# Attention scores: the second product of each split score as two 64-row matmuls, keys of odd blocks stored low over high

## The chip, the cores and the metric

The kernel runs on one core of a Trainium2 chip. The metric is the time of one execution on the device, in microseconds. One of the executions is profiled, and all rows below are from that one.

## The reference, cut to what matters

The kernel computes one layer of a hybrid backbone: adaLN modulation, a pooling mixer beside differential attention with six heads, an output projection, and a mixture of 16 experts. What the change touches is the attention of the 2048 sample tokens. Each head has two query and two key vectors of 64 numbers per token; the keys are 256 cached ones and the 2048 of the sample:

```python
s = jnp.einsum('bqhnd,bkhnd->bnhqk', q, k).astype(jnp.float32) * (1.0 / math.sqrt(HEAD_DIM))
a = jax.nn.softmax(s, axis=-1)
a = a[:, 0] - lam * a[:, 1]
return jnp.einsum('bhqk,bkhv->bqhv', a.astype(v.dtype), v)
```

## The kernel before

Four stages run one after another: the heads (projections and attention, up to about 1874 us in the trace), the output projection, the choice of tokens by experts, and the experts. Only the heads are touched.

The heads run in steps. A step belongs to a head h and a block i of 128 tokens (16 sample blocks and one of the prompt), and it does work of three kinds at once: the **front** is scores, maximum and exponentials of block i of head h-1; the **back** is the weighted sum of values for the block before it; and **qkv/kq** is projection, normalisation and rotation of block i of head h. h = 0 only projects, h = 1 to 5 do all three, and h = 6 has no projection left and does half of a modulation product in its place (`modulation_half`, L843). So 96 steps have scores of a sample block: 80 with h = 1 to 5, 16 with h = 6. Most of a head's steps run in a hardware loop.

Each engine has its own program, written by hand as functions per step, and waits for the others by semaphores; `Event` counts what each step adds to one. On TensorE (`body` in its block) a step is: `scores(s, 0)`, `attention_back`, `scores(s, 1)`, first half of `project`, `turn_kq`, second half of `project`. In `scores`, c is the first or second of the two softmaxes of differential attention. The 2304 keys are taken in two groups, of 1024 and of 1280 columns, since one score row fills five banks of PSUM, and both c use the same banks: c = 1 waits for the exponentials of c = 0 (`exp_done`). `turn` transposes the mixed weights of the block before in groups of 2, 4, 4, 4 and 4 blocks of keys, and `weighted` multiplies them by values; the first `turn` stands between the two parts of the second group of scores.

To keep precision, queries and keys are split into a rounded high part and a low rest, and both halves are laid over the 128 rows of the array: the keys as high over low, the queries once as high over low and once as low over high. So a score tile is two matmuls of 128 rows that accumulate (`half`), and gives the sum of all four products of parts. `split_kq` (ScalarE) writes the high parts into `parts`, `low_kq` (GpSimd) the low ones, `turn_kq` (TensorE) transposes them, and `copy_kq` (VectorE) puts the transposed keys at their place in `kT`. `past_low` does the same for the cached keys, once per head.

Of the kernel before, what the change touches and what calls it, by code (L numbers as in the profile page):

```python
# [21 lines left out]
F32R = mybir.dt.float32r  # L22
BF16 = mybir.dt.bfloat16
U32 = mybir.dt.uint32
ALU = mybir.AluOpType
# [130 lines left out]
def stage_heads(nc, g, io, outs):  # L156
# [7 lines left out]
    with ExitStack() as ctx:  # L164
# [34 lines left out]
        rot = sb("rot", [P, 4, HD])  # L199
        parts = sb("parts", [P, 4, 3, HD])  # L200
        past = sb("past", [P, NPAST, 2, HD])
        past_parts = sb("past_parts", [P, NPAST, 2, 2, HD])
# [31 lines left out]
        c_raw = sb("c_raw", [P, 2, KD])  # L234
        cT = sb("cT", [P, KD, 2])
        scT = sb("scT", [P, KD, 2])
        ss = sb("ss", [P, NT])
        ms = sb("ms", [P, NT])
        rinv = sb("rinv", [P, NT])
        inv_w = sb("inv_w", [P, 2])  # L240
        edge = sb("edge", [P, 2, 2, PAD])
        pscale = sb("pscale", [P, 2])
# [21 lines left out]
        w_blk = ep  # L264
        p_tok = kTp_lent.rearrange("p (a n) -> p a n", a=2)
        picker = past_parts[:].rearrange("p a b l d -> p (a b l d)")[0:2, 0:2 * P].rearrange("p (b n) -> p b n", b=2)
# [62 lines left out]
        qkn_done, cos_done, rot_done, lo_done = (event(n, on_kq(1)) for n in ("qkn_done", "cos_done", "rot_done", "qk_lo"))  # L329
        sin_done, hi_done, kq_ready, kq_copied = (event(n, on_kq(2)) for n in ("sin_done", "qk_hi", "kq_ready", "kq_copied"))  # L330
# [9 lines left out]
        block = ctx.enter_context(nc.Block())  # L340

# [37 lines left out]
        def _(sp):  # L379
# [110 lines left out]
            sp.dma_start(inv_w[:], io["pool_inv_width"]).then_inc(small_in, 16)  # L490
            sp.dma_start(edge[:], io["pool_edge"]).then_inc(small_in, 16)
            with nc.allow_non_contiguous_dma(reason="256 small constants"):
                sp.dma_start(pscale[:], io["pool_scale"][0].rearrange("(k p) -> p k", p=P)).then_inc(small_in, 16)
# [108 lines left out]
        def _(pe):  # L602
            def scores(s, c):
                head = s.h - 1
                if c == 0:
                    if s.front == "sample":
                        qT_in[s.par].wait(pe, s, 16)
                    else:
                        kq_copied.wait(pe, s)
                    if s.zero:  # L610
                        kq_copied.wait(pe, s)
                        pe.wait_ge(past_copied, s.h)
                        qk_copied.wait(pe, s)
                        v_copied.wait(pe, s)
                for n, (lo, hi) in enumerate(groups_of(s.front)):

                    if c == 1 and s.front == "sample":
                        exp_done.wait(pe, s, n + 1)
                    elif s.front == "sample" and not s.zero:
                        exp_done.wait(pe, s, n - 1)  # L620
                    else:
                        exp_done.wait(pe, s)
                    stationary = qT[:, s.par] if s.front == "sample" else qTp[:, head % 2]
                    at = lo if s.front == "sample" else 1024 * c
                    parts_of = [(lo, min(lo + 1024, hi)), (min(lo + 1024, hi), hi)]
                    for first, last in parts_of:
                        if first == last:
                            continue
                        if first > lo and c == 0 and s.back == "sample":
                            turn(s, 0)  # L630
                        for half in range(2):
                            lhs = stationary[:, (2 * c + half) * P:(2 * c + half + 1) * P]
                            for x in range(first, last, 512):
                                y = min(x + 512, last)
                                keys = kT[:, head % 2, c, x:y] if s.front == "sample" else kTp[:, head % 2, c, :]
                                mm = nc.tensor.matmul(ps_s[:, at + x - lo:at + y - lo], lhs, keys, start=(half == 0),  # L636
                                                      stop=(half == 1))
                    mm.then_inc(s_ready.sem, 1)
# [17 lines left out]
            def weighted(s, n):  # L656

                head = s.h - 1 if s.back == "sample" else s.h - 2
                blocks = TGROUPS[n] if s.back == "sample" else [0]
                if n < ACT_COPIES:  # L660
                    aT_act.wait(pe, s, n + 1)
                else:
                    aT_dve.wait(pe, s, n - ACT_COPIES + 1)
                if n == 0:
                    qk_copied.wait(pe, s)
                    v_copied.wait(pe, s)
                    mod2_done.wait(pe, s)
                    o_done.wait(pe, s)
                for m, b in enumerate(blocks):
                    vals = v[:, head % 2, b, :] if s.back == "sample" else vp[:, head % 2, :]  # L670
# [40 lines left out]
            def turn_past(s, turned):  # L711
                pe.wait_ge(past_hi, s.h + 1)
                pe.wait_ge(past_lo, s.h + 1)
                kq_copied.wait(pe, turned)
                o_lo.wait(pe, s)
                aT_dve.wait(pe, s, dve_copies(s))
                aT_act.wait(pe, s, act_copies(s))
                for t in range(NPAST):
                    for c in range(2):
                        mm = nc.tensor.transpose(ps_t[:, 0, (NPAST * c + t) * P:(NPAST * c + t + 1) * P],  # L720
                                                 past_parts[:, t, c].rearrange("p l d -> p (l d)"), g.ident[:])
                mm.then_inc(past_ready, 1)
                pe.wait_ge(past_copied, s.h + 1)

            def turn_kq(s):
# [8 lines left out]
                for c in range(2):  # L734
                    for half in range(2):
                        mm = nc.tensor.transpose(ps_t[:, 1, (2 * c + half) * P:(2 * c + half + 1) * P],
                                                 parts[:, c, half:half + 2, :].rearrange("p l d -> p (l d)"),
                                                 g.ident[:])
# [148 lines left out]
        def _(act):  # L887
# [38 lines left out]
            def split_kq(s):  # L926
                rot_done.wait(act, s, 1)
                kq_ready.wait(act, s)
                nc.scalar.copy(parts[:, :, 0, :].bitcast(F32R), rot[:]).then_inc(hi_done.sem, 1)
                nc.scalar.copy(parts[:, 0:2, 2, :].bitcast(F32R), rot[:, 0:2, :]).then_inc(hi_done.sem, 1)  # L930

            def split_past(s):
                act.wait_ge(past_in, 32 * (s.h + 1))
                if s.h:
                    act.wait_ge(past_ready, s.h)
                nc.scalar.copy(past_parts[:, :, :, 0, :].bitcast(F32R), past[:]).then_inc(past_hi, 1)
# [115 lines left out]
            nc.scalar.activation(scT[:], cT[:], ACT.Silu).then_inc(c_silu, 1)  # L1052
# [19 lines left out]
        def _(pool):  # L1072
# [5 lines left out]
            def rotate(s):  # L1078
# [5 lines left out]
                else:  # L1084
                    tab_in[s.prev_par].wait(pool, s, 0)
                t = tab[:, s.prev_par]
# [10 lines left out]
                hi_done.wait(pool, s)  # L1097
                lo_done.wait(pool, s)
                if not s.zero and s.h:
                    pool.wait_ge(ctx_saved, 32 * s.h)  # L1100
                nc.gpsimd.tensor_tensor(rot[:], cosp[:], sinp[:], ALU.add).then_inc(rot_done.sem, 1)

            def low_kq(s):
# [3 lines left out]
                nc.gpsimd.tensor_tensor(parts[:, :, 1, :].bitcast(F32R), rot[:], parts[:, :, 0, :],  # L1107
# [45 lines left out]
        def _(dve):  # L1153
# [51 lines left out]
            def past_low(s):  # L1205
                dve.wait_ge(past_hi, s.h + 1)
                nc.vector.tensor_tensor(past_parts[:, :, :, 1, :].bitcast(F32R), past[:],
                                        past_parts[:, :, :, 0, :], ALU.subtract).then_inc(past_lo, 1)
                dve.wait_ge(past_ready, s.h + 1)
                nc.vector.tensor_copy(kT[:, s.h % 2, :, 0:PAST], ps_t[:, 0, :].rearrange("p (c n) -> p c n", c=2)  # L1210
                                      ).then_inc(past_copied, 1)

            def copy_kq(s):
# [3 lines left out]
                else:  # L1217
                    qT_saved[s.par].wait(dve, s)
                    qdst = qT_out[:, s.par, :]
                    kdst = kT[:, s.h % 2, :, bass.ds(PAST + P * (s.i - 1), P)]  # L1220
# [231 lines left out]
            nc.vector.tensor_copy(cT[:], c_raw[:].rearrange("p b k -> p k b")).then_inc(c_packed, 1)  # L1452
# [893 lines left out]
```

## Time and profile before

| what | value |
|---|---|
| median of three runs | 3627.33 us (3627.05 to 3629.14) |
| profiled execution, its own time | 3625.62 us |
| span in its trace | 3623.9 us |
| mean granted TensorE clock | 0.957 of full |

The span runs from the first to the last instruction of the trace; the execution's own time has 1.7 us around it. The profiled execution is 1.7 us below the median. PE in the rows is TensorE's matmuls, PEld its weight loads, each matmul having one; DVE is VectorE, ACT ScalarE, POOL GpSimd. Matmuls overlap: a row's duration is longer than the distance from one start to the next, and it is this distance that the engine can't go below.

### The profile page before, as it was taken

How to read it: one execution, taken by the hardware profiler on the slowest of the kernel's cores; microseconds unless marked ns; L12 is line 12 of the kernel's file. 1: busy time of each engine (PE TensorE's matmuls, PEld its weight loads, DVE VectorE, ACT ScalarE, POOL GpSimd, SP SyncE). 2: the span in 40 equal slices, each digit the busy share in tenths (PEclk: the TensorE clock that was granted, in tenths of full speed). 3: DMA queues.
4: the chain of work that ended last, by engine and by line, in shares of the span. 5: the costliest groups of instructions: out<-in, count | busy, mean ns of one | idle time of the engine just before them, and what ended most of it. 6: DMA issues, size and time to landing. Idle time of an engine off the chain costs nothing. (4 is left out here: it accounts for less than half of the span.)

```text
span 3623.9 us, 69749 instructions
## 1 busy us (share of the span) xinstructions
PE 3329.2 (92%) x23563; PEld 3036.2 (84%) x23563; DVE 2312.6 (64%) x3952; ACT 1626.5 (45%) x3581; POOL 639.8 (18%) x864
## 2 busy tenths in 40 slices
PE   7979999999999999999966992799999999999997
PEld 3868988988989989986645872699999999999997
DVE  3877877878878878877753444455555555555553
ACT  2435666656656656654431110344433444443442
POOL 0532222232332232220000000010001101000001
PEclk8989999999999999999988995799999999999998
DMA  6644335435434344432225540555555666555553
GB/s 212 229 170 148 118 103 168 129 104 159 128 124 145 119 132 123 130 121 83 93 70 190 197 162 25 174 178 182 178 175 177 186 187 187 187 175 181 180 176 83
DMA packets 357239, 542.43 MB, mean 150 GB/s; under 512 B 26104, under 2 KB 280568, under 8 KB 341882
## 3 DMA queue, kind: packets, MB, share of 16 engines
q1 hardware_dynamic: 346880, 505.26, 42.7%
q0 software_dynamic: 10240, 35.66, 4.5%
q8 instruction: 65, 1.06, 0.1%
q14 instruction: 54, 0.44, 0.0%
HBM read 439.11 MB, written 101.74 MB: 149 GB/s over the span
## 5 line engine op out<-in xcount | busy, mean ns | idle before, releaser
L2066 PE MATMUL ps_gu<-xT,e_w 128*128 128x272 f32 x6144 | 788.7, 290 | 5.8 <-DVE xT L2213 5.6
L2066 PEld LDWEIGHTS ps_gu<-xT,e_w 128*128 128x128 f32 x6144 | 779.1, 189 | 9.6 <-issue 9.4
L2208 DVE TENSOR_TENSOR e_w<-e_raw,e_w 128x2048 fp32r<-128x2048 f32 x192 | 439.9, 2291 | 336.3 <-ACT e_w L2133 317.9
L1181 DVE TENSOR_REDUCE mx<-ps_s 128x1 f32<-128x1024 f32 (+2 forms) x396 | 520.1, 1320 | 77.6 <-PE ps_s L636 77.6
L907 ACT ACTIVATE e<-ps_s,negm 128x1024 f32<-128x1024 f32 (+1 forms) x384 | 465.6, 1218 | 228.4 <-DVE negm L1189 228.4
L636 PE MATMUL ps_s<-kT,qT 128*128 128x512 f32 (+1 forms) x1920 | 472.6, 386 | 28.4 <-ACT e L907 16.8
L672 PE MATMUL ps_m<-v,aT 128*128 128x128 f32 x3456 | 477.3, 280 | 2.9
L672 PEld LDWEIGHTS ps_m<-v,aT 128*128 128x128 f32 x3456 | 424.0, 192 | 31.9 <-issue 16.2
L636 PEld LDWEIGHTS ps_s<-kT,qT 128*128 128x128 f32 x1920 | 350.5, 193 | 95.3 <-ACT e L907 17.2
L2085 PE MATMUL ps_gu<-hid,e_w 128*128 128x272 f32 x3072 | 417.4, 292 | 0.0
L2133 ACT CAST e_w<-e_raw 128x2048 fp32r<-128x2048 f32 x192 | 365.5, 1903 | 94.7 <-DMA e_raw<-w_gate 91.8
L706 PE MATMUL ps_m<-w,hT 128*128 128x384 f32 x2040 | 395.2, 342 | 3.6 <-DVE o L1236 1.8
L2085 PEld LDWEIGHTS ps_gu<-hid,e_w 128*128 128x128 f32 x3072 | 392.9, 188 | 2.1
L706 PEld LDWEIGHTS ps_m<-w,hT 128*128 128x128 f32 x2040 | 352.5, 190 | 4.4 <-issue 4.4
L895 ACT COPY aT<-ps_t 128x512 f32<-128x512 f32 (+2 forms) x390 | 205.8, 528 | 239.6 <-PE ps_t L653 239.1
L1174 DVE SCALAR_TENSOR_TENSOR e<-e,coef 128x512 f32<-128x512 f32 (+1 forms) x480 | 308.8, 693 | 3.4
L653 PE MATMUL ps_t<-ident,e 128*128 128x128 f32 x1728 | 272.7, 276 | 21.2 <-DVE e L1174 18.2
L653 PEld LDWEIGHTS ps_t<-ident,e 128*128 128x128 f32 x1728 | 201.0, 141 | 50.9 <-DVE e L1174 33.3
L1642 PE MATMUL ps_y<-wo,cat_o 128*128 128x512 f32 x816 | 196.5, 397 | 48.1 <-DMA w_router_sb<-w_router 47.6
L1642 PEld LDWEIGHTS ps_y<-wo,cat_o 128*128 128x128 f32 x816 | 152.7, 190 | 79.4 <-DMA w_router_sb<-w_router 47.9
L1076 POOL TENSOR_TENSOR r<-ms,nhalf 128x4 f32<-128x4 f32 x102 | 110.5, 1084 | 494.0 <-ACT ms L919 494.0
L2150 ACT CAST hid<-e_h 128x544 fp32r<-128x544 f32 x64 | 41.5, 648 | 316.6 <-DVE e_h L2246 316.6
(233 smaller groups left out, 3563.8 us busy)
## 6 DMA issues: line engine op xcount, KB each, us to landing
hT<-hT_d SPq DMA_DIRECT2D x85, 1024.0 KB, 5.6
e_raw<-w_gate SPq DMA_DIRECT2D x64, 1024.0 KB, 5.2
e_raw<-w_up SPq DMA_DIRECT2D x64, 1024.0 KB, 5.3
e_raw<-w_down SPq DMA_DIRECT2D x64, 1024.0 KB, 7.5
qT_d<-qT_out SPq DMA_DIRECT2D x96, 256.0 KB, 5.6
qT<-qT_d SPq DMA_DIRECT2D x96, 256.0 KB, 2.8
tab<-tabs_d SPq DMA_DIRECT2D x85, 256.0 KB, 2.7
hT_d<-hT SPq DMA_DIRECT2D x17, 1024.0 KB, 4.1
```

What stands on the lines that cost most here:

```text
L636: mm = nc.tensor.matmul(ps_s[:, at + x - lo:at + y - lo], lhs, keys, start=(half == 0), stop=(half == 1))
L653: mm = nc.tensor.transpose(ps_t[:, n % 2, m * P:m * P + P], src[:, b * P:b * P + P], g.ident[:])
L672: mm = nc.tensor.matmul(ps_m[:, 0:P], aT[:, n % 2, m * P:m * P + P], vals, start=(b == 0), stop=(b == last))
L706: mm = nc.tensor.matmul(projected(s), hT[:, s.par, a, k, :], w[:, s.h % 2, b, k, :], start=(k == 0 and a + b == 0), stop=(k == KD - 1 and ...
L907: nc.scalar.activation(out, src, ACT.Exp, bias=negm[:, s.par, c:c + 1], scale=HD ** -0.5, accum_out=acc).then_inc(exp_done.sem, 1)
L1174: nc.vector.scalar_tensor_tensor(a, b, coef[:], a, ALU.mult, ALU.add).then_inc(mixed.sem, 1)
L1181: nc.vector.tensor_reduce(mx[:, c, n:n + 1], ps_s[:, at:at + hi - lo], AX, ALU.max).then_inc(mx_part.sem, 1)
L1642: mm = nc.tensor.matmul(ps_y[:, par, half, :], cat[:, par, k, a, :], w[:, b, k, 512 * half:512 * half + 512], start=(k == 0 and a + b == 0 ...
L2066: mm = nc.tensor.matmul(ps_gu[:, 2 * (s % 2) + f, 0:SLOTS], w_view(s, a)[:, k, f * P:f * P + P], xT[:, b, k, :], start=(k == 0 and a + b = ...
L2085: mm = nc.tensor.matmul(ps_gu[:, 2 * (d % 2) + f, 0:SLOTS], w_view(s, a)[:, k, f * P:f * P + P], hid[:, b, k, :], start=(k == 0 and a + b ...
L2133: nc.scalar.copy(w[:, s % RING, 0, :], raw[:, s % RAW, :]).then_inc(w_hi, 1)
L2208: nc.vector.tensor_tensor(w[:, s % RING, 1, :], raw[:, s % RAW, :], w[:, s % RING, 0, :].bitcast(F32), ALU.subtract).then_inc(w_lo, 1)
```

## The change

The queries are laid out otherwise: once high over high, once low over low. The keys of every second block of 128 (odd ones, and of the cached keys the second 128) are stored low over high, in the second half of `kT`; the values are read in the same new order (`block_of`). The first product of a score tile, high queries against both parts of the keys, stays a matmul of 128 rows and 512 columns. The second product, low queries against high keys, now has 64 rows: for one tile of 512 keys it uses rows 0 to 63 of the array, for the other rows 64 to 127. The product of the two low parts is no longer formed. The last 256 columns of the second group keep two full products each, as four matmuls of 128 columns in place of two of 256.

To write the parts so, ScalarE's second copy covers the keys too, GpSimd's `low_kq` is two operations in place of one, `turn_kq` waits for the second of them before it transposes the keys, and `rotate` adds in place (`rot` is now `cosp`), its waits standing ahead of the first multiplication. Small constants move into space of other tiles, without new waits.

```diff
-        rot = sb("rot", [P, 4, HD])
-        parts = sb("parts", [P, 4, 3, HD])
+        rot = cosp
+
+        parts_flat = sb("parts", [P, 26 * HD])
+        parts = parts_flat[:, 0:16 * HD].rearrange("p (j l d) -> p j l d", j=4, l=4)
+        outer_hi = parts_flat[:, 0:22 * HD].rearrange("p (x m d) -> p x m d", x=2, d=HD)[:, :, 0:8:4, :]
...
+        HALF = KEYS // 2
+
+        def key_column(s):
...
+            return P * at + (HALF if swapped(s) else 0)
+
+        def swapped(s):
+            return not s.zero and s.par == 0
...
-                    stationary = qT[:, s.par] if s.front == "sample" else qTp[:, head % 2]
-                    at = lo if s.front == "sample" else 1024 * c
-                    parts_of = [(lo, min(lo + 1024, hi)), (min(lo + 1024, hi), hi)]
-                    for first, last in parts_of:
-                        if first == last:
-                            continue
-                        if first > lo and c == 0 and s.back == "sample":
-                            turn(s, 0)
+                    if s.front == "sample":
+                        keys = kT[:, head % 2, c]
+                        both = [qT[:, s.par, (2 * c + m) * P:(2 * c + m + 1) * P] for m in range(2)]
+                        pair = ((lo, lo // 2), (lo + 512, HALF + lo // 2))
+                        for at, x in pair:
+                            nc.tensor.matmul(ps_s[:, at:at + 512], both[0], keys[:, x:x + 512], start=True, stop=False)
+
+
+                        for m, (at, x) in enumerate(pair):
+                            r = slice(HD * m, HD * m + HD)
+                            mm = nc.tensor.matmul(ps_s[:, at:at + 512], both[1][r], keys[r, x:x + 512], start=False, stop=True)
+                        if hi - lo > 1024:
+                            if c == 0 and s.back == "sample":
+                                turn(s, 0)
+                            for m in range(2):
+                                at, x = lo + 1024 + P * m, HALF * m + lo // 2 + 512
+                                for half in range(2):
+                                    mm = nc.tensor.matmul(ps_s[:, at:at + P], both[half], keys[:, x:x + P],
+                                                          start=(half == 0), stop=(half == 1))
...
+                lo_done.wait(pe, s, 2)
                 for c in range(2):
                     mm = nc.tensor.transpose(ps_t[:, 0, c * P:c * P + P],
-                                             parts[:, 2 + c, 0:2, :].rearrange("p l d -> p (l d)"), g.ident[:])
...
-                nc.scalar.copy(parts[:, 0:2, 2, :].bitcast(F32R), rot[:, 0:2, :]).then_inc(hi_done.sem, 1)
+                nc.scalar.copy(outer_hi.bitcast(F32R), rot[:].rearrange("p (x c) d -> p x c d", x=2)).then_inc(hi_done.sem, 1)
...
-                nc.gpsimd.tensor_tensor(parts[:, :, 1, :].bitcast(F32R), rot[:], parts[:, :, 0, :],
+                nc.gpsimd.tensor_tensor(parts[:, 0:2, 2:4, :].bitcast(F32R),
+                                        rot[:, 0:2, :].rearrange("p c (o d) -> p c o d", o=1).broadcast_to([P, 2, 2, HD]),
+                                        parts[:, 0:2, 1:2, :].broadcast_to([P, 2, 2, HD]),
+                                        ALU.subtract).then_inc(lo_done.sem, 1)
+                nc.gpsimd.tensor_tensor(parts[:, 2:4, 2, :].bitcast(F32R), rot[:, 2:4, :], parts[:, 2:4, 1, :],
                                         ALU.subtract).then_inc(lo_done.sem, 1)
```

On TensorE, from the scores of c = 0 to the first weighted sum of one step, there stand before (ps_s holds scores, ps_t transposes, ps_m weighted sums):

```order
L636 MATMUL ps_s<-kT,qT 128x512 x8
L653 MATMUL ps_t<-ident,e 128x128 x2
L636 MATMUL ps_s<-kT,qT 128x256 x2
L653 MATMUL ps_t<-ident,e 128x128 x4
L672 MATMUL ps_m<-v,aT 128x128 x2
```

and at the same place now:

```order
L653 MATMUL ps_s<-kT,qT 128x512 x2
L658 MATMUL ps_s<-kT,qT 128x512 x2
L653 MATMUL ps_s<-kT,qT 128x512 x2
L658 MATMUL ps_s<-kT,qT 128x512 x2
L687 MATMUL ps_t<-ident,e 128x128 x2
L665 MATMUL ps_s<-kT,qT 128x128 x4
L687 MATMUL ps_t<-ident,e 128x128 x4
L706 MATMUL ps_m<-v,aT 128x128 x2
```

No work moved past other work: of eight matmuls of 512 columns, the two pairs at L658 are those that now use 64 rows (the built program gives them a tile of 64 by 128, at row 0 and at row 64; all others here have the whole array), and two of 256 columns became four of 128. The same holds for c = 1.

On GpSimd, the stretch of a step from the rotation to the low parts was

```order
L1087 TENSOR_TENSOR cosp<-qkn,tab 128x256
L1093 TENSOR_TENSOR sinp<-qkn,tab 128x8x16 x2
L134 REGISTER_ALU
L1101 TENSOR_TENSOR rot<-cosp,sinp 128x256
L134 REGISTER_ALU
L1130 TENSOR_TENSOR orr<-oms,nhalf 128x1
L134 REGISTER_ALU
L1107 TENSOR_TENSOR parts<-rot,parts 128x4x64
```

and is now

```order
L1133 TENSOR_TENSOR sinp<-qkn,tab 128x8x16 x2
L134 REGISTER_ALU
L1137 TENSOR_TENSOR cosp<-cosp,sinp 128x256
L134 REGISTER_ALU x2
L1170 TENSOR_TENSOR orr<-oms,nhalf 128x1
L134 REGISTER_ALU
L1143 TENSOR_TENSOR parts<-cosp,parts 128x2x128
L1147 TENSOR_TENSOR parts<-cosp,parts 128x2x64
```

The low parts are written by two operations, the first for the queries (each twice), the second for the keys.

## Rows read from the trace of the kernel before

**Rows 1.** The page: span; two groups (line, shapes, count | busy us, mean ns).
```profile
span 3623.9 us, 69749 instructions
...
L2066 PE MATMUL ps_gu<-xT,e_w 128*128 128x272 f32 x6144 | 788.7, 290 | 5.8 <-DVE xT L2213 5.6
...
L636 PE MATMUL ps_s<-kT,qT 128*128 128x512 f32 (+1 forms) x1920 | 472.6, 386 | 28.4 <-ACT e L907 16.8
```

**Rows 2.** Stretches: heads 1 to 5, head 6; length, busy PE, PEld, DVE, ACT, POOL, clock, DMA.
```profile
256.00:1600.00 1344.00, 1297.72 (x8545) 1190.30 (x8546) 1066.68 (x2160) 826.59 (x2306) 384.40 (x587) 0.98 0.42 130
1600.00:1874.00 274.00, 254.28 (x1540) 186.16 (x1538) 195.21 (x394) 126.40 (x250) 16.32 (x28) 0.99 0.27 87
```

**Rows 3.** Timeline of PE, one step of head 3: start us, length us, line, tiles, count.
```profile
999.27 2.01 PE L636 MATMUL ps_s<-kT,qT 128*128 128x512 f32 x8
1001.12 0.38 PE L653 MATMUL ps_t<-ident,e 128*128 128x128 f32 x2
1001.26 0.49 PE L636 MATMUL ps_s<-kT,qT 128*128 128x256 f32 x2
1001.58 0.60 PE L653 MATMUL ps_t<-ident,e 128*128 128x128 f32 x4
...
1003.20 1.06 PE L672 MATMUL ps_m<-v,aT 128*128 128x128 f32 x8
1004.09 0.60 PE L653 MATMUL ps_t<-ident,e 128*128 128x128 f32 x4
...
1007.81 2.33 PE L636 MATMUL ps_s<-kT,qT 128*128 128x512 f32 x10
1009.97 2.25 PE L706 MATMUL ps_m<-w,hT 128*128 128x384 f32 x12
1012.06 0.60 PE L736 MATMUL ps_t<-ident,parts 128*128 128x128 f32 x4
...
1012.61 0.38 PE L745 MATMUL ps_t<-ident,parts 128*128 128x128 f32 x2
...
1014.93 1.32 PE L636 MATMUL ps_s<-kT,qT 128*128 128x512 f32 x5
```

**Rows 4.** Waits of PEld, 846.6 to 1065.9 us (14 steps): total us, times, longest.
```profile
PEld ps_m L672 <- issue: 3.0, 12, 0.3
PEld ps_t L653 <- DVE e L1174: 3.0, 8, 0.7
```

**Rows 5.** Waits of PE, 1615 to 1850 us (15 steps of head 6).
```profile
PE ps_t L653 <- DVE e L1174: 12.1, 21, 0.9
```

**Rows 6.** Timeline of PE and PEld around a transpose of 16 rows, experts stage.
```profile
2702.95 0.26 PEld L2038 LDWEIGHTS ps_x<-ident,xg 128*128 128x128 f32 x2
2703.07 0.38 PE L2038 MATMUL ps_x<-ident,xg 128*128 128x128 f32 x2
...
2703.37 0.14 PEld L2040 LDWEIGHTS ps_x<-ident,xg 16*128 16x128 f32 x1 [0.16 <-issue]
2703.38 0.23 PE L2040 MATMUL ps_x<-ident,xg 16*128 16x16 f32 x1
2703.54 0.79 PEld L2085 LDWEIGHTS ps_gu<-hid,e_w 128*128 128x128 f32 x6
2703.54 0.89 PE L2085 MATMUL ps_gu<-hid,e_w 128*128 128x272 f32 x5
```

**Rows 7.** Timeline of PE, head 6: matmuls with two weight columns, then a transpose.
```profile
1668.99 3.62 PE L843 MATMUL ps_m<-w_lent,scT 128*2 128x256 f32 x16
1672.54 0.33 PE L754 MATMUL ps_t<-ident,on 128*128 128x128 f32 x1
```

**Rows 8.** Timeline of PEld: eight weight loads in a row.
```profile
1004.42 0.97 PEld L672 LDWEIGHTS ps_m<-v,aT 128*128 128x128 f32 x8
```

**Rows 9.** Timeline of POOL in the same step of head 3.
```profile
1008.02 0.88 POOL L1093 TENSOR_TENSOR sinp<-qkn,tab 128x128 f32<-128x128 f32 x2
...
1010.91 0.74 POOL L1107 TENSOR_TENSOR parts<-rot,parts 128x256 fp32r<-128x256 f32 x1
```

More of the change, by code:

```diff
@@ L264, in stage_heads @@
         w_blk = ep
+        inv_w = qTp_lent[:, 512:514]
+        c_raw = qTp_lent[:, 560:560 + 2 * KD].rearrange("p (b k) -> p b k", b=2)
+        cT = qTp_lent[:, 576:576 + 2 * KD].rearrange("p (k b) -> p k b", b=2)
+        ss, ms, rinv = (qTp_lent[:, 600 + 20 * n:600 + 20 * n + NT] for n in range(3))
+        pscale = qTp_lent[:, 514:516]
+        edge = qTp_lent[:, 520:520 + 4 * PAD].rearrange("p (a b n) -> p a b n", a=2, b=2)
         p_tok = kTp_lent.rearrange("p (a n) -> p a n", a=2)
-        picker = past_parts[:].rearrange("p a b l d -> p (a b l d)")[0:2, 0:2 * P].rearrange("p (b n) -> p b n", b=2)
+        past_hi_at = past_flat.rearrange("p (t m d) -> p t m d", t=NPAST, d=HD)[:, :, 0:3:2, :]
+        past_lo_at = past_flat[:, HD:7 * HD].rearrange("p (t m d) -> p t m d", t=NPAST, d=HD)[:, :, 0:3:2, :]
+        picker = past_flat[0:2, 0:2 * P].rearrange("p (b n) -> p b n", b=2)
         cat_a = aT[:].rearrange("p a n -> p (a n)").rearrange("p (t l n) -> p t l n", t=4, l=2)
@@ L328, in stage_heads @@
         sq_done = event("sq_done", on_kq(4))
-        qkn_done, cos_done, rot_done, lo_done = (event(n, on_kq(1)) for n in ("qkn_done", "cos_done", "rot_done", "qk_lo"))
-        sin_done, hi_done, kq_ready, kq_copied = (event(n, on_kq(2)) for n in ("sin_done", "qk_hi", "kq_ready", "kq_copied"))
+        qkn_done, cos_done, rot_done = (event(n, on_kq(1)) for n in ("qkn_done", "cos_done", "rot_done"))
+        sin_done, hi_done, lo_done, kq_ready, kq_copied = (
+            event(n, on_kq(2)) for n in ("sin_done", "qk_hi", "qk_lo", "kq_ready", "kq_copied"))
         qT_saved = [event(f"qT_saved{q}", lambda h, i, f, b, qkv, kq: 16 if kq and i else 0, q) for q in range(2)]
@@ L340, in stage_heads, with block_of @@
         block = ctx.enter_context(nc.Block())
+        HALF = KEYS // 2
+        def key_column(s):
+            if s.j is not None:
+                at = (s.first + s.odd + 1) // 2 + s.j
+            else:
+                at = (s.i + 1) // 2
+            return P * at + (HALF if swapped(s) else 0)
+        def swapped(s):
+            return not s.zero and s.par == 0
+        def block_of(b):
+            if b >= BLOCKS - 2:
+                return b
+            return 2 * (b % 4 + b // 8 * 4) + b // 4 % 2
         def groups_of(kind):
@@ L489, in _ @@
                 sp.dma_start(sg_raw[:], io["subln_g"][0].rearrange("(p o) -> p o", o=1)).then_inc(lam_loaded, 16)
[L490 to L491 removed]
+            sp.dma_start(inv_w, io["pool_inv_width"]).then_inc(small_in, 16)
+            sp.dma_start(edge, io["pool_edge"]).then_inc(small_in, 16)
             with nc.allow_non_contiguous_dma(reason="256 small constants"):
[L493 removed]
+                sp.dma_start(pscale, io["pool_scale"][0].rearrange("(k p) -> p k", p=P)).then_inc(small_in, 16)
             for n, name in enumerate(("q_norm_g", "k_norm_g")):
@@ L622, in scores @@
                         exp_done.wait(pe, s)
-                    stationary = qT[:, s.par] if s.front == "sample" else qTp[:, head % 2]
-                    at = lo if s.front == "sample" else 1024 * c
-                    parts_of = [(lo, min(lo + 1024, hi)), (min(lo + 1024, hi), hi)]
-                    for first, last in parts_of:
-                        if first == last:
-                            continue
-                        if first > lo and c == 0 and s.back == "sample":
-                            turn(s, 0)
-                        for half in range(2):
[L632 to L637, printed above, removed]
+                    if s.front == "sample":
[15 more added lines that the diff above has]
+                                                          start=(half == 0), stop=(half == 1))
+                    else:
+                        for half in range(2):
+                            mm = nc.tensor.matmul(ps_s[:, 1024 * c:1024 * c + P],
+                                                  qTp[:, head % 2, (2 * c + half) * P:(2 * c + half + 1) * P],
+                                                  kTp[:, head % 2, c, :], start=(half == 0), stop=(half == 1))
@@ L669, in weighted @@
                 for m, b in enumerate(blocks):
-                    vals = v[:, head % 2, b, :] if s.back == "sample" else vp[:, head % 2, :]
+                    vals = v[:, head % 2, block_of(b), :] if s.back == "sample" else vp[:, head % 2, :]
                     last = BLOCKS - 1 if s.back == "sample" else 0
@@ L736, in turn_kq @@
                         mm = nc.tensor.transpose(ps_t[:, 1, (2 * c + half) * P:(2 * c + half + 1) * P],
-                                                 parts[:, c, half:half + 2, :].rearrange("p l d -> p (l d)"),
+                                                 parts[:, c, 2 * half:2 * half + 2, :].rearrange("p l d -> p (l d)"),
                                                  g.ident[:])
@@ L743, in turn_kq @@
                     turn_pool(s)
+                lo_done.wait(pe, s, 2)
                 for c in range(2):
                     mm = nc.tensor.transpose(ps_t[:, 0, c * P:c * P + P],
-                                             parts[:, 2 + c, 0:2, :].rearrange("p l d -> p (l d)"), g.ident[:])
+                                             parts[:, 2 + c, 1 + int(swapped(s)):3 + int(swapped(s)), :].rearrange("p l d -> p (l d)"),
+                                             g.ident[:])
                 mm.then_inc(kq_ready.sem, 1)
@@ L928, in split_kq @@
                 kq_ready.wait(act, s)
-                nc.scalar.copy(parts[:, :, 0, :].bitcast(F32R), rot[:]).then_inc(hi_done.sem, 1)
-                nc.scalar.copy(parts[:, 0:2, 2, :].bitcast(F32R), rot[:, 0:2, :]).then_inc(hi_done.sem, 1)
+                nc.scalar.copy(parts[:, :, 1, :].bitcast(F32R), rot[:]).then_inc(hi_done.sem, 1)
+                nc.scalar.copy(outer_hi.bitcast(F32R), rot[:].rearrange("p (x c) d -> p x c d", x=2)).then_inc(hi_done.sem, 1)
             def split_past(s):
@@ L935, in split_past @@
                     act.wait_ge(past_ready, s.h)
-                nc.scalar.copy(past_parts[:, :, :, 0, :].bitcast(F32R), past[:]).then_inc(past_hi, 1)
+                nc.scalar.copy(past_hi_at.bitcast(F32R), past[:]).then_inc(past_hi, 1)
             def copy_projected(s):
@@ L1051, in _ @@
             act.wait_ge(c_packed, 1)
-            nc.scalar.activation(scT[:], cT[:], ACT.Silu).then_inc(c_silu, 1)
+            nc.scalar.activation(scT[:], cT, ACT.Silu).then_inc(c_silu, 1)
             act.wait_ge(lam_step, 2)
@@ L1085, in rotate @@
                     tab_in[s.prev_par].wait(pool, s, 0)
+                hi_done.wait(pool, s)
+                lo_done.wait(pool, s)
+                if not s.zero and s.h:
+                    pool.wait_ge(ctx_saved, 32 * s.h)
                 t = tab[:, s.prev_par]
@@ L1096, in rotate @@
                 sin_done.wait(pool, s, 2)
[L1097 to L1100, printed above, removed]
                 nc.gpsimd.tensor_tensor(rot[:], cosp[:], sinp[:], ALU.add).then_inc(rot_done.sem, 1)
@@ L1206, in past_low @@
                 dve.wait_ge(past_hi, s.h + 1)
-                nc.vector.tensor_tensor(past_parts[:, :, :, 1, :].bitcast(F32R), past[:],
-                                        past_parts[:, :, :, 0, :], ALU.subtract).then_inc(past_lo, 1)
+                nc.vector.tensor_tensor(past_lo_at.bitcast(F32R), past[:],
+                                        past_hi_at, ALU.subtract).then_inc(past_lo, 1)
                 dve.wait_ge(past_ready, s.h + 1)
-                nc.vector.tensor_copy(kT[:, s.h % 2, :, 0:PAST], ps_t[:, 0, :].rearrange("p (c n) -> p c n", c=2)
+                nc.vector.tensor_copy(kT[:, s.h % 2].rearrange("p c (x n) -> p c x n", x=2)[:, :, :, 0:P],
+                                      ps_t[:, 0, :].rearrange("p (c x n) -> p c x n", c=2, x=2)
                                       ).then_inc(past_copied, 1)
```

16 lines of the change are left out of this document (4 added, 12 removed).

## The prediction

> **What bounds the kernel now.** I began with the page for the span and the counts, and went to the stretches by stage, because the change touches the heads alone. In heads 1 to 5 [rows 2] PE is busy 1298 of 1344 us at a clock of 0.98, DVE 1067, ACT 827. Busy says little where matmuls overlap, so I took one steady step from PE's timeline [rows 3] and read distances between starts. The step runs from 999.27 to 1014.93, 15.66 us. Eight score matmuls of 512 columns take 1001.12 - 999.27 = 1.85 us, 0.231 each; eight matmuls of 128 columns 1004.09 - 1003.20 = 0.89, 0.111 each; the first half of the projection 1012.06 - 1009.97 = 2.09 for 12, 0.174 each. Together with 36 and 25 pieces of 128 columns, 24 of the projection and the 256-column ones, that fills some 15 of the 15.66 us. So TensorE bounds these steps, and what is added to it or taken away shows nearly one to one.
>
> What is not filled are small waits of the weight loads. Over 14 steps [rows 4] they wait 3.0 us ahead of the first weighted sum (its weights are still being copied) and 3.0 us for DVE's mixing: 0.43 us a step at most. Part of that costs PE nothing, since a load normally runs ahead of its matmul; I take 0.30 us of it as idle PE (0.2 to 0.43).
>
> Head 6 is different: PE waits 12.1 us in 15 steps for DVE ahead of the transposes of the mixed weights [rows 5], 0.81 us a step, all of it between the scores of c = 0 and those of c = 1.
>
> **What one pair costs now and then.** A "pair" is two score tiles of 512 columns; a step has four (two groups, two c). Before, its second products are two matmuls at 0.231: 0.462 us. After, they are two 64-row matmuls in different rows of the array, with matmuls of the whole array ahead of them and behind them. The trace of before has no 64-row matmul. Its nearest rows are those of a transpose of 16 rows in the experts [rows 6], with no wait of its own, 128 times in the run.
>
> - **Going in.** Two transposes of the whole array start at 2703.07, and the 16-row one at 2703.38, 0.31 us later. Two such pieces normally take 0.22 [rows 3]. So 0.09 us are lost. 
> - **The load.** Eight loads take 0.97 us, the last one 0.19 of it [rows 8]: 0.11 from one to the next. Exposed, it costs 0.11.
> - **Coming out.** The next whole-array matmul starts at 2703.54, 0.16 later, its load with it. Less the 0.11 of the 16-row load, about 0.05 remain. The five matmuls behind take 0.89 us; four distances of 788.7/6144 = 0.128 and a length of 0.29 [rows 1] would be 0.80, so about one load is exposed there too.
> - A second change of tile says the same: 16 matmuls with two weight columns (0.216 each where they run undisturbed) start at 1668.99, the transpose behind them at 1672.54 [rows 7], 3.55 for 3.45: 0.10 lost.
>
> For the pair that makes: 0.09 until the array is empty, 0.11 for the first half's load, 0.11 for the second half's load (which runs while the first half computes, in other rows), 0.231 for the second half's columns, 0.05 to 0.10 until it is empty again, of which I take 0.07, and 0.11 for the load behind. Sum 0.72, less 0.462: **+0.26 us a pair** (0.23 to 0.28).
>
> The Trainium skill, "TensorEngine Tiling (Array Packing)", section Key Properties, says that changing the tiling mode, not just the tile, drains TensorE. The trace agrees: 0.09 us going in. [...]
>
> **The other parts.** The last 256 columns were two matmuls in 1001.58 - 1001.12 less two transposes, 0.46 - 0.22 = 0.24 us; four of 128 columns at 0.111 are 0.44: +0.20 us per c, 0.40 a step. For c = 0 they stand just where the loads wait for the first weighted sum, so they fill that gap: this is the first part of the 0.30.
>
> POOL: the first low operation writes as many numbers as the old one (0.74 us), the second half as many; 0.88 for two of 128 columns [rows 9] gives 0.44. The old one ended at 1011.65; the new second one would end at about 1012.1, and PE transposes keys at 1012.61 [rows 3], later still by what c = 1 grows. Hidden, with 0.5 us to spare; beyond that it would hold TensorE itself. ACT's longer copy (some 0.1 us) lies beside POOL's 0.74. The earlier waits of the rotation are for things of the step before, and for the output of prompt keys and values that was issued about a step earlier: nothing. DVE's copies keep their sizes, the cached keys' one comes once a head. In the group of 1024, DVE's maximum starts only when its mixing is done, so it doesn't feel the pair.
>
> **The sum.** Heads 1 to 5: 4 x 0.26 + 0.40 - 0.30 = +1.14 us a step, 80 steps: +91. Head 6: what c = 0 grows (0.72) goes into the 0.81 us of waiting for DVE, c = 1 grows by 2 x 0.26 + 0.20 = 0.72, 16 steps: +12. Together +103 us. Against the profiled execution's 3625.6 us that is 3729; the median of the runs shown is 1.7 higher, so **3730 us**. With 0.23 and 0.28 a pair, and 0.43 and 0.20 of filled waits, it is +80 to +120: 3707 to 3750 for this case alone.
>
> **The rivals.**
>
> *The halves don't run side by side.* The second half's columns follow the first half's: a load hidden, 0.231 more, so +0.12 a pair, 0.38. Then 80 x (1.52 + 0.10) + 16 x (0.76 + 0.20) = +145: 3772. No row has two matmuls in different rows of the array, so nothing excludes it.
>
> *No stop at the change of tile.* If loads for 64 rows run ahead under the whole-array matmul, a pair's halves take 0.23 together, -0.23 a pair. That is -0.92 + 0.40 - 0.20 = -0.72 in 80 steps (DVE's mixing is then what PE waits for more, which I put at 0.1 to 0.2 given back) and -0.26 in 16: -45 to -62, about 3572. Against it: 16 rows and two columns both stopped [rows 6, 7]. For it: neither is a 64-row tile. Where it decides: with E us a pair the sum is 80 x (4 E + 0.10) + 16 x (2 E + 0.20) = 352 E + 11, so the kernel gets faster below E = -0.03, that is when the two halves with the stops around them take under 0.43 us.
> The Trainium skill, "TensorE: Matmul & The Clock Gate", section Part 3: Packing small matmuls, lets matmuls in distinct row groups start about 4 ns apart, with loads overlapping where row groups differ. It would make this rival's pair, and no run here shows it so far.
>
> *Part of the switch is hidden.* If only one of the exposed loads and neither drain beyond it counts, a pair costs about +0.04: 80 x 0.26 + 16 x 0.28 = +25, 3652. With both loads hidden and the drains left it is -0.07 a pair: -13, 3614.
>
> **How the numbers follow.** Forecast 0.58, halves in sequence 0.15, part of the switch hidden and slower 0.10, about nothing 0.03, no stop (or loads hidden) and so faster 0.14. A measurement of this kernel tells about 0.2% (7 us) from no change. Slower 0.83, same 0.03, faster 0.14. The range must leave out no more than 0.2: the faster cases and no change are 0.17, so it starts within the partly hidden case, at 3672, and reaches over the sequence case to 3785.
>
> **What would show it.** At the new score line of 64 rows: its first matmul some 0.3 us after the start of the one before it (0.23 + 0.09), with its load starting at the same moment; the second half's start 0.11 us (side by side) or 0.23 (in sequence) after the first has its weights; the matmul behind with its load exposed again. The step of head 3 at about 16.8 us; waits of loads ahead of the first weighted sum gone; in head 6 a step growing by about half as much. Wrong would be: loads at the 64-row line that start ahead of their matmuls, a key transpose that waits for POOL, or PE waiting longer for DVE's mixing.

## The result, and the profile after

The changed kernel takes 3702.18 us (median of four runs, 3700.07 to 3706.68), the kernel before 3627.19 in the same comparison: a ratio of 1.0207, 95% interval 1.019 to 1.0225. It is 75 us slower; 103 were forecast, and 3707 to 3750 were given for this case. The profiled execution has 3702.42 us of its own and a span of 3700.7.

The page after, the groups of the score matmuls (line, shapes, count | busy us, mean ns | idle before):

```profile
L653 PE MATMUL ps_s<-kT,qT 128*128 128x512 f32 x768 | 276.4, 442 | 28.6 <-ACT e L943 16.7
...
L658 PE MATMUL ps_s<-kT,qT 64*128 64x512 f32 x768 | 194.5, 503 | 0.0
L658 PEld LDWEIGHTS ps_s<-kT,qT 64*128 64x128 f32 x768 | 72.6, 186 | 143.3 <-issue 143.3
```

Against the one group of [rows 1], half of the 1536 matmuls of 512 columns now have 64 rows. Their 768 loads last 186 ns each, which would be 143 us one by one, and occupy only 72.6: they overlap in pairs. And ahead of them the weight loads stand idle for 143.3 us, with no semaphore to wait for, where loads before ran ahead.

One step of head 3 on PE's timeline after, and the start of the next, from the scores of c = 0 on. These scores correspond to the first four rows and the seventh row of [rows 3]:

```profile
1006.66 0.63 PE L653 MATMUL ps_s<-kT,qT 128*128 128x512 f32 x2
...
1015.45 0.71 PE L653 MATMUL ps_s<-kT,qT 128*128 128x512 f32 x2
1016.09 0.50 PE L658 MATMUL ps_s<-kT,qT 64*128 64x512 f32 x2
1016.52 0.73 PE L653 MATMUL ps_s<-kT,qT 128*128 128x512 f32 x2
1017.19 0.49 PE L658 MATMUL ps_s<-kT,qT 64*128 64x512 f32 x2
1017.61 0.66 PE L665 MATMUL ps_s<-kT,qT 128*128 128x128 f32 x4
1018.11 2.31 PE L740 MATMUL ps_m<-w,hT 128*128 128x384 f32 x12
...
1020.80 0.38 PE L780 MATMUL ps_t<-ident,parts 128*128 128x128 f32 x2
...
1023.12 0.63 PE L653 MATMUL ps_s<-kT,qT 128*128 128x512 f32 x2
1023.68 0.49 PE L658 MATMUL ps_s<-kT,qT 64*128 64x512 f32 x2
1024.10 0.73 PE L653 MATMUL ps_s<-kT,qT 128*128 128x512 f32 x2
1024.77 0.49 PE L658 MATMUL ps_s<-kT,qT 64*128 64x512 f32 x2
1025.19 0.44 PE L687 MATMUL ps_t<-ident,e 128*128 128x128 f32 x2
```

and its weight loads:

```profile
1023.68 0.19 PEld L658 LDWEIGHTS ps_s<-kT,qT 64*128 64x128 f32 x2 [0.36 <-issue]
1024.10 0.30 PEld L653 LDWEIGHTS ps_s<-kT,qT 128*128 128x128 f32 x2 [0.24 <-issue]
1024.77 0.18 PEld L658 LDWEIGHTS ps_s<-kT,qT 64*128 64x128 f32 x2 [0.36 <-issue]
```

A pair is read off the last of these rows. From the first whole-array matmul to the halves 1023.68 - 1023.12 = 0.56, two distances of 0.231 and 0.10 to empty the array. The halves hold the array for 1024.10 - 1023.68 = 0.42: one load (0.11), 512 columns (some 0.22, an estimate from the 0.231 of [rows 3]) and 0.09 until it is empty. The whole-array matmuls behind take 1024.77 - 1024.10 = 0.67, 0.11 more than the first two, for a load that starts with its matmul. That is 0.10 + 0.42 + 0.11 = 0.63 for what took 0.462: **+0.17 us a pair**. Each load of a half starts with its matmuls and not before; but the two loads of a pair take 0.19 us together, as long as one, where two whole-array loads take 0.30.

Next, the waits that the prediction let fill up. Of [rows 4], "PEld ps_m L672 <- issue" and "PEld ps_t L653 <- DVE" have no row of that kind left in 14 steps of head 3 (878 to 1105 us):

```profile
PEld ps_s L658 <- issue: 19.7, 54, 0.4
PEld ps_s L653 <- issue: 6.6, 27, 0.2
PEld ps_s L665 <- issue: 3.4, 14, 0.2
PEld ps_t L687 <- issue: 3.1, 13, 0.2
PEld ps_m L706 <- DVE aT L1236: 2.0, 12, 0.2
```

What is left are mainly the stops at the changes of tile. (Over heads 1 to 5, the loads' waits for DVE fall from 13.8 us in 39 times to 5.5 in 10.)

In head 6, PE's wait for DVE stays as it was in [rows 5], again over 15 steps (1687 to 1930 us):

```profile
PE ps_t L687 <- DVE e L1214: 11.6, 21, 0.8
```

PE's timeline of one step of head 6, from the scores of c = 0 to the third group of transposes, before and then after:

```profile
1672.62 2.19 PE L636 MATMUL ps_s<-kT,qT 128*128 128x512 f32 x8
...
1677.39 0.66 PE L653 MATMUL ps_t<-ident,e 128*128 128x128 f32 x4 [0.61 <-DVE e L1174]
```

```profile
1747.84 0.71 PE L653 MATMUL ps_s<-kT,qT 128*128 128x512 f32 x2
...
1752.60 0.66 PE L687 MATMUL ps_t<-ident,e 128*128 128x128 f32 x4 [0.62 <-DVE e L1214]
```

It takes 1677.39 - 1672.62 = 4.77 us before and 1752.60 - 1747.84 = 4.76 after, so the longer scores of c = 0 don't lengthen this part. What they fill are the loads' waits for DVE ahead of the first two groups of transposes (0.55 and 0.19 us in this step before, 0.38 and none after), not the wait ahead of the third.

GpSimd's two operations correspond to the second of [rows 9]:

```profile
1018.52 0.74 POOL L1143 TENSOR_TENSOR parts<-cosp,parts 128x256 fp32r<-128x256 f32 x1
1019.22 0.46 POOL L1147 TENSOR_TENSOR parts<-cosp,parts 128x128 fp32r<-128x128 f32 x1
```

The second one ends at 1019.68, 1.1 us before the keys are transposed at 1020.80.

### The profile page after: what moved, and what is told of

Same layout as the page of the kernel before. It is cut to its first block and busy times, and to the rows that moved or that the text cites. A ratio compares the mean times of both kernels' runs of the same rounds, so it can differ in the third digit from the quotient of the medians.

```text
span 3700.7 us, 70614 instructions
## 1 busy us (share of the span) xinstructions
PE 3414.1 (92%) x23947; PEld 2975.4 (80%) x23947; DVE 2321.9 (63%) x3952; ACT 1637.7 (44%) x3581; POOL 684.7 (19%) x966
## 5 line engine op out<-in xcount | busy, mean ns | idle before, releaser
L740 PE MATMUL ps_m<-w,hT 128*128 128x384 f32 x2040 | 403.3, 346 | 2.8 <-DVE o L1277 1.8
L653 PE MATMUL ps_s<-kT,qT 128*128 128x512 f32 x768 | 276.4, 442 | 28.6 <-ACT e L943 16.7
L658 PE MATMUL ps_s<-kT,qT 64*128 64x512 f32 x768 | 194.5, 503 | 0.0
L658 PEld LDWEIGHTS ps_s<-kT,qT 64*128 64x128 f32 x768 | 72.6, 186 | 143.3 <-issue 143.3
## 6 DMA issues: line engine op xcount, KB each, us to landing
qT_d<-qT_out SPq DMA_DIRECT2D x96, 256.0 KB, 5.6
qT<-qT_d SPq DMA_DIRECT2D x96, 256.0 KB, 2.6
tab<-tabs_d SPq DMA_DIRECT2D x85, 256.0 KB, 2.7
```

What stands on the lines that cost most here:

```text
L653: nc.tensor.matmul(ps_s[:, at:at + 512], both[0], keys[:, x:x + 512], start=True, stop=False)
L740: mm = nc.tensor.matmul(projected(s), hT[:, s.par, a, k, :], w[:, s.h % 2, b, k, :], start=(k == 0 and a + b == 0), stop=(k == KD - 1 and ...
```

## The experiments

The theory after this reading is called A: a pair costs 0.17 us because of the two changes of tile around it, what else the change brings to TensorE is the four small matmuls, and part of both goes into waits that were there. The rivals differ from run to run. All ratios are against the kernel before.

**The second product over 128 rows, all else as changed.**

```diff
-                            mm = nc.tensor.matmul(ps_s[:, at:at + 512], both[1][r], keys[r, x:x + 512], start=False, stop=True)
+                            mm = nc.tensor.matmul(ps_s[:, at:at + 512], both[1], keys[:, x:x + 512], start=False, stop=True)
```

> The changed kernel with its second products over all 128 rows again (low queries against both parts of the keys), so no change of tile; the new layout, the four 128-column matmuls, the two GpSimd operations and the waits stay. Theory A: the 64-row halves with the stops around them cost what the trace after shows, 0.165 us a pair (0.10 in, 0.42 for both halves, 0.11 for the exposed load behind, less 0.46), and 352 pairs count: 3702 - 58 = 3644 us. Rival B: a pair costs the 0.26 us that was forecast, and something else gives time back: 3702 - 92 = 3610, below the kernel before. Rival C: the growth comes from waits elsewhere (GpSimd, the first pass): 3690 or more.

Measured: 3645.48 us, 1.0058 (1.0041 to 1.0075). So the 64-row halves cost 57 us and the rest of the change 19, near theory A's 58. Over ten steps, from the start of VectorE's negation to its start ten steps on, a step of head 3 takes (1021.58 - 863.01)/10 = 15.86 us before, (1033.29 - 872.57)/10 = 16.07 here and (1062.77 - 897.23)/10 = 16.55 after; one of head 6 (1823.62 - 1664.55)/10 = 15.91, (1841.71 - 1681.05)/10 = 16.07 and (1903.32 - 1739.27)/10 = 16.41. In head 3 four pairs add 0.48, not 4 x 0.17 = 0.68: 0.20 fill waits. In head 6 they add 0.34, two pairs: those of c = 0 disappear in the waits for DVE.

But 80 x 0.48 + 16 x 0.34 is 44 us and not 57. Most of the rest lies in the five steps at a change of head. From the start of the first negation of such a step to that of the next step, the five together take 83.2 us before, 82.1 here and 93.7 after. From here to after they grow by 11.6, where five steps at 0.48 would be 2.4. In each of them TensorE waits 2.2 us for exponentials, in all three kernels alike, and behind this wait its granted clock falls in most of them. The ten us behind the first of these waits, before, here and after (length, busy PE, PEld, DVE, ACT, POOL, clock, DMA):

```profile
549.10:559.10 10.00, 10.00 (x47) 9.03 (x48) 6.45 (x15) 5.76 (x18) 2.70 (x5) 0.83 1.12 349
```

```profile
552.96:562.96 10.00, 9.89 (x46) 8.83 (x47) 6.08 (x15) 5.25 (x13) 3.12 (x6) 0.83 1.12 352
```

```profile
565.03:575.03 10.00, 9.85 (x38) 8.00 (x39) 4.55 (x9) 4.77 (x10) 3.11 (x6) 0.66 1.08 335
```

At the five changes of head the clock of these ten us is 0.83, 1.00, 0.70, 0.83 and 0.83 before, 0.83, 0.83, 1.00, 1.00 and 0.83 here, and 0.66, 0.66, 0.67, 0.52 and 0.66 after. Values between 0.50 (1.2 GHz) and 1.00 (2.4 GHz) are a mix of these two levels. Why the low level lasts longer in the changed kernel, no run here shows. So the pairs add about 44 us to the steps, and that theory A's 58, which had neither filled waits nor the clock, met 57 is in part luck.

**Both halves in rows 0 to 63.** (`r = slice(0, HD)` for both; the second half's product then takes other parts, as the expectation says.)

> The changed kernel with both halves of a pair in rows 0 to 63 of the array, so they can't run side by side; the second one then multiplies the low part of the queries by the low part of the keys in place of the high one. The number of tile changes is as before. Theory A (the halves run side by side in the changed kernel, loads and columns): about 0.21 to 0.23 us more a pair, 352 pairs: +75 to +81, 3777 to 3783 us; the second half's load runs under the first half's columns. Rival D (the records only look simultaneous, and the halves take turns already): 3702, no change.

Measured: 3787.78 us, 1.045 (1.0432 to 1.0467), 86 more than the changed kernel, somewhat above the 75 to 81 expected. Its timeline:

```profile
1000.23 0.71 PE L653 MATMUL ps_s<-kT,qT 128*128 128x512 f32 x2
1000.87 0.73 PE L658 MATMUL ps_s<-kT,qT 64*128 64x512 f32 x2
1001.53 0.73 PE L653 MATMUL ps_s<-kT,qT 128*128 128x512 f32 x2
```

The halves hold the array for 1001.53 - 1000.87 = 0.66 us in place of 0.42: 0.24 more, times 352 is 84. So the halves of the changed kernel do run side by side, and the rival of halves in sequence is out.

**The last 256 columns as two matmuls of 256.**

```diff
-                            for m in range(2):
-                                at, x = lo + 1024 + P * m, HALF * m + lo // 2 + 512
-                                for half in range(2):
-                                    mm = nc.tensor.matmul(ps_s[:, at:at + P], both[half], keys[:, x:x + P],
-                                                          start=(half == 0), stop=(half == 1))
+                            at, x = lo + 1024, lo // 2 + 512
+                            last = keys.rearrange("p (m n) -> p m n", m=2)[:, :, x:x + P]
+                            for half in range(2):
+                                mm = nc.tensor.matmul(ps_s[:, at:at + 2 * P], both[half], last,
+                                                      start=(half == 0), stop=(half == 1))
```

> The changed kernel with the last 256 columns as two matmuls of 256, the moving operand being two stretches of 128 in the two halves of the key buffer, in place of four of 128. Theory A (a 128-column matmul costs its load, 0.11 us, so four cost 0.20 more than two of 256, and for c = 0 this lies in the wait ahead of the first weighted sum): 0.20 in each of 96 steps, -19: 3683 us. Rival E (that wait is no cover): 0.40 a step, -38: 3664. Rival F (two stretches read as slowly as two matmuls): 3702.

Measured: 3678.06 us, 1.0144 (1.0127 to 1.0161), 24 us less than the changed kernel, 0.25 a step. That is between A (0.20) and E (0.40) and nearer to A: most of what the small matmuls of c = 0 cost was covered by the wait.

**One stretch of 64-row matmuls per softmax.** In the second group the halves come first and start the accumulation, behind those of the first group:

```diff
+                        for n_, product in enumerate((wide, low) if lo == 0 else (low, wide)):
+                            mm = product(n_ == 0)
```

(`wide` holds the two whole-array products, `low` the two halves, each with `start=first, stop=not first`.)

> The changed kernel with the order of the second group turned round: its 64-row halves come first (they start the accumulation), right behind those of the first group, and its whole-array matmuls after them. So a softmax has one stretch of 64-row matmuls in place of two, and half as many changes of tile; the work is the same. Theory A (the price is per change of tile: 0.10 to empty the array and 0.11 for an exposed load, each way): about 0.40 us less per c, -64 in heads 1 to 5 and -6 in head 6, a part of it given back to waits for DVE's mixing: 3632 to 3645 us. Rival G (each 64-row matmul is slow by itself, wherever it stands): 3702.

Measured: 3646.21 us, 1.0056 (1.0039 to 1.0073), 56 us less than the changed kernel with the same matmuls in another order.

```profile
1014.11 0.63 PE L655 MATMUL ps_s<-kT,qT 128*128 128x512 f32 x2
1014.66 0.73 PE L661 MATMUL ps_s<-kT,qT 64*128 64x512 f32 x4
1015.33 0.73 PE L655 MATMUL ps_s<-kT,qT 128*128 128x512 f32 x2
1015.90 0.38 PE L695 MATMUL ps_t<-ident,e 128*128 128x128 f32 x2
```

and the loads of its four halves:

```profile
1014.66 0.30 PEld L661 LDWEIGHTS ps_s<-kT,qT 64*128 64x128 f32 x4 [0.36 <-issue]
```

Four halves hold the array for 1015.33 - 1014.66 = 0.67, where two held it for 0.42: two more cost 0.25, about their columns. All four loads are through 0.30 us after the first one starts, so those of the second pair run ahead of its matmuls again. The price is that of the change of tile, and rival G is out. At 0.40 per c the saving would be 0.80 a step; a step of head 3 got 16.55 - (1036.58 - 876.53)/10 = 0.55 shorter. The rest went to waits for mixing, as expected.

**Both of these, and the layout alone.** These two kernels combine the edits above.

> The changed kernel with one stretch of 64-row matmuls per softmax (the second group's halves first) and the last 256 columns as two matmuls of 256 over two stretches of keys. Theory A (tile changes and the four small matmuls are separate prices that add): 3646 with the one, less the 24 that the other gave alone: 3622 us, 4 below the kernel before. Rival H (with less to do, TensorE only waits longer for VectorE's mixing): 3640 or more.

Measured: 3621.95 us, 0.9993 (0.9984 to 1.0002): as said, the prices add, and the result can't be told from the kernel before.

> The changed kernel with second products over all 128 rows and the last columns as two matmuls of 256: TensorE's work is that of the kernel before, and only the layout, the two GpSimd operations, ScalarE's longer copy and the new waits are left of the change. Theory A (these cost nothing): 3626 us, as the kernel before. Rival C (they hold TensorE or the first pass): 3633 or more, since the kernel with 128-row products and four small matmuls took 3645.

Measured: 3628.06 us, 1.0005 (0.9996 to 1.0015). Layout, GpSimd's second operation, the longer copy and the moved waits cost nothing that shows. (The first scores start anywhere from 256.0 to 261.7 us in these traces, 256.4 before and 260.2 after, also among kernels whose first pass is the same; that is not the change.)

**VectorE's order.** The third group of weights is mixed ahead of the first maximum: in the kernel with both edits, in the kernel before, and in the changed kernel alone.

```diff
+                if s.back == "sample":
+                    mix(s, 2)
                 if s.front:
                     maximum(s, 0, 0)
                 if s.back == "sample":
-                    mix(s, 2)
                     mix(s, 3)
```

> As the kernel with one stretch of 64-row matmuls and two matmuls of 256 at the end, and VectorE mixes the third group of weights ahead of the first maximum in place of behind it, so that TensorE's third group of transposes need not wait for it. Theory A (part of what the shorter TensorE work gives is lost in waiting for the mixing): 8 to 25 us less than without the new order, 3597 to 3614 us. Rival I (the later maximum delays the exponentials by as much): no less than without it, 3622.

Measured: 3608.49 us, 0.9956 (0.9942 to 0.997), 13 less than without it.

> The kernel before with VectorE's order changed alone: the third group of weights mixed ahead of the first maximum. It shows what TensorE's waits for the mixing were worth before the change, of which the forecast let 0.30 us a step be filled. Theory A: 0.1 us in 80 steps and 0.3 to 0.4 in the 16 of head 6: 3612 to 3616 us. Rival J (these waits lie beside others that last as long): 3626, no change.

Measured: 3612.69 us, 0.9964 (0.995 to 0.9977). These waits were worth 11.5 us in the kernel before.

> The changed kernel with VectorE's order changed alone, as it was tried on the kernel before, where it gave 11.5 us. Theory A (the longer scores fill TensorE's waits for the mixing in heads 1 to 5, so there is nothing left to gain there, and in head 6 they fill all but a part): 0 to 5 us less than 3702, 3697 to 3702. Rival L (the waits were not filled but moved): 11 us less, 3690.

Measured: 3697.42 us, 1.0198 (1.0185 to 1.0211), 5 less than the changed kernel's 3702, with intervals that overlap. Ten steps of head 3 take (1061.97 - 896.65)/10 = 16.53 with the new order and 16.55 without; ten of head 6 take (1897.97 - 1737.50)/10 = 16.05 and 16.41. In the kernel before, the order gave (1020.48 - 863.14)/10 = 15.73 for 15.86, and (1813.69 - 1657.67)/10 = 15.60 for 15.91. So the changed kernel had filled these waits in head 3, and not in head 6.

**The first transposes ahead of the second group's whole-array products.**

```diff
                         for n_, product in enumerate((wide, low) if lo == 0 else (low, wide)):
+                            if n_ and lo and c == 0 and s.back == "sample":
+                                turn(s, 0)
                             mm = product(n_ == 0)
                         if hi - lo > 1024:
-                            if c == 0 and s.back == "sample":
-                                turn(s, 0)
```

> As the kernel with one stretch of 64-row matmuls, two matmuls of 256 and the new order of mixing, and for c = 0 the first transposes of mixed weights stand ahead of the second group's whole-array products, so that the copy of their result runs under 0.46 us of matmuls more. Theory A (in that kernel the loads ahead of the first weighted sum wait 2.8 us in 11 of 13 steps again, because the shorter last matmuls no longer cover the copy): 0.15 to 0.25 us a step in 80 steps, 3589 to 3597 us. Rival K (the transposes then wait for the mixing of the first group): 3608 or more.

Measured: 3601.58 us, 0.9933 (0.992 to 0.9945), 7 less than without it, where 11 to 19 were expected. Waits of the weight loads, 870 to 1080 us, without the move and with it:

```profile
PEld ps_m L714 <- issue: 2.8, 11, 0.3
...
PEld ps_t L695 <- DVE e L1222: 1.2, 2, 0.8
```

```profile
PEld ps_t L695 <- issue: 4.2, 5, 0.9
PEld ps_t L695 <- DVE e L1222: 3.4, 8, 0.7
```

The wait ahead of the first weighted sum (L714) has no row any more, but the transposes (L695) now wait longer, as rival K had it. This is the fastest of the kernels here, 0.67% below the kernel before. Of that, 11.5 us can be had without 64-row matmuls, by the order of mixing alone; between 3612.69 with the old products and 3608.49 with merged 64-row ones the intervals overlap. The move of the transposes was not tried with the old products.

## Why the prediction came out as it did

The direction held, and so did the main mechanism: the stop at each change of tile decides, and the kernel is slower. The size was off by 28 of 103 us, and one step of the sum failed.

- **Going in.** 0.09 forecast, 0.10 measured. The load starts with its matmul, as the 16-row transpose had shown [rows 6].
- **The second half's load.** This is the step that failed: "0.11 for the second half's load (which runs while the first half computes, in other rows)" put the second half 0.11 behind the first. Both loads start together and so do both halves; 0.11 fell away. It was laid out as one load after another because all loads of the trace before had come so [rows 8]; no two of them went to different rows. The Trainium skill, "TensorEngine Tiling (Array Packing)", section Key Properties, says of tiles that different ones can load weights and multiply in parallel. The trace agrees: two loads in 0.19 us.
- **Coming out.** 0.07 to empty the array forecast, 0.09 measured (0.42 less 0.11 and 0.22), and one exposed load of 0.11 as forecast. A pair is +0.17 and not +0.26, and below even the lower end of 0.23 that was given for it. With it the pairs' share is 352 x 0.17 = 60 us, where 92 were forecast; some 44 of the 60 show in the steps, the others went into waits.
- **The rest.** +11 us forecast (the four small matmuls less 0.30 of filled waits in 80 steps, and 0.20 in head 6), 19 measured. The waits of head 3 did fill, as the rows after and the order of mixing show; but the longer scores filled them where both are there, and with the pairs gone the small matmuls cost 0.21 a step of head 3 where 0.10 was counted.
- **Head 6.** The growth at c = 0 was to go into the 0.81 us a step of [rows 5]. It goes into waits for DVE, as a step grew by the price of two pairs, 0.34 us, and not of four. But it is the loads' waits ahead of the first two groups of transposes that it fills; the 12.1 us of [rows 5] are still 11.6.
- **The clock.** The forecast has no term for it. The steps grew by 16.55 - 15.86 = 0.69 us in head 3, where +1.14 was forecast, and by 16.41 - 15.91 = 0.50 in head 6, where it was +0.72. That makes 80 x 0.69 + 16 x 0.50 = 63 us, 40 below the forecast. More than half of the gap to 75 lies in the five steps at a change of head (93.7 us for 83.2), where the granted clock is low for longer. That the total missed by only 28 is luck to that extent.
- **GpSimd, ScalarE, VectorE.** Nothing forecast, nothing found; the key transposes waited for the second operation 1.3 us in the whole run.
- **The rivals.** Halves in sequence: out, by the kernel that forces them (+86). No stop: out, as the loads stand idle ahead of all 384 pairs of the trace. Part of the switch hidden: the load of the second half is what it had right, though its 3652 needed one exposed load less as well. (Its +0.04 a pair is one exposed load and both drains, 0.11 + 0.09 + 0.07 + 0.231 less 0.462; by its words, without the drains, it would be -0.12.)

## What to carry to other kernels

Halves of the array do work side by side, loads and columns, but each change of tile costs about 0.2 us here (0.1 to empty the array, 0.11 for a load that can't run ahead), so a lone pair of 512 columns loses: gather the matmuls of one tile shape, by letting either of two accumulated products come first, before counting the gain. Of the nearest rows ask what their form can't show (here, two loads into different rows), and bound that from below too. Where a small wait is expected to cover one growth, count it once for all growth in that place. And before a total is taken to confirm a price, add up the steps: here they gave 44 of 57 us, and most of the rest lay in five steps with a lower granted clock.

## What was not expected of the hardware

- Two weight loads for rows 0 to 63 and 64 to 127 take 0.19 us together, as one; into the same rows they take 0.29 us:

```profile
1000.87 0.29 PEld L658 LDWEIGHTS ps_s<-kT,qT 64*128 64x128 f32 x2 [0.36 <-issue]
```

- A moving operand of two stretches of 128 columns is as good as one of 256: in the kernel with both edits and the new order of mixing, the two 256-column matmuls start at 1005.93 and the next ones at 1006.17, 0.24 us as in [rows 3]:

```profile
1005.93 0.40 PE L673 MATMUL ps_s<-kT,qT 128*128 128x256 f32 x2
1006.17 2.25 PE L748 MATMUL ps_m<-w,hT 128*128 128x384 f32 x12
```
